# Four pairs of float32 projections computed with Strassen's seven block products, on one core

## The edit

The 8 chunks are taken as 4 pairs. With two token blocks, two chunks and the sum cut into halves of 8 feature tiles, a pair is a 2x2 by 2x2 product of blocks; it is computed with seven block products of 8 matmuls each, in the order 1, 5, 6, 3, 7, 2, 4, where it was eight block products' worth of matmuls. Products 1, 2 and 3 read weights as loaded; 5, 6, 7 and 4 read sums of weight blocks, which VectorE makes in four "forms" of four pieces (128x1024 elements each). VectorE also makes four sums of activation blocks, once, and combines the seven products with seven adds of 128x512 a pair. The side program's VectorE part becomes a generator: `beside(n)` executes its next n steps, waits included, between the forms and adds.

```diff
--- before.py
+++ after.py
...
-        def vector_program(v):
+        def vector_steps(v):
             v.wait_ge(vec_loaded, 64)
             for n in range(4):
                 v.wait_ge(loaded, 16 * (9 * min(n + 1, 2) + 6 * max(n - 1, 0)))
@@ -999,40 +999,79 @@
 
                     v.tensor_tensor(z[j][:, 1, :], z[j][:, 1, :], z[j][:, 2, :], ALU.add)
                     v.drain()
+                    yield
                     v.scalar_tensor_tensor(z[j][:, 1, :], z[j][:, 1, :], 0.5, z[j][:, 0, :], ALU.mult, ALU.subtract)
                     v.drain()
+                    yield
                     v.tensor_tensor(z[j][:, 1, :], z[j][:, 1, :], vec[:, j, :], ALU.mult)
                     v.drain()
+                    yield
                     v.tensor_tensor(z[j][:, 0, :], z[j][:, 0, :], z[j][:, 1, :], ALU.add)
                     v.drain()
+                    yield
                 v.tensor_tensor(kk[:, :], z[1][:, 0, :], vec[:, 3, :], ALU.mult)
                 v.drain()
+                yield
                 v.tensor_tensor(z[1][:, 1, :], kk[:, :], kk[:, :], ALU.mult)
                 v.drain()
+                yield
                 v.tensor_reduce(stat[:, 0, :], z[1][:, 1, :].rearrange("p (h c) -> p h c", h=NH), AX,
                                 ALU.add).then_inc(squared, 1)
+                yield
+                if n >= 2:
+                    for _pause in range(4):
+                        yield
 
                 v.wait_ge(rooted, n + 1)
                 v.tensor_scalar(stat[:, 2, :], stat[:, 1, :], 1e-12, None, ALU.max)
                 v.drain()
                 v.reciprocal(stat[:, 3, :], stat[:, 2, :])
                 v.drain()
+                yield
                 kk3 = kk[:, :].rearrange("p (h c) -> p h c", h=NH)
                 v.tensor_tensor(kk3, kk3, stat[:, 3, :].unsqueeze(2).broadcast_to([P, NH, HD]),
                                 ALU.mult).then_inc(done, 1)
-        return vector_program, gpsimd_program
+                yield
+                yield
+        return vector_steps, gpsimd_program
     return make
+
+
+PAIR_ORDER = (1, 5, 6, 3, 7, 2, 4)
+PAIR_SUMS = ("u2", "u4", "y01", "u3", "y11", "y00", "y10")
+PAIR_LOADS = ((0, 0), (0, 1), (1, 0), (1, 1), (1, 2), (1, 3), (0, 2), (0, 3))
...
+    def wait_freed(self, sp, i):
+
+        n, q = self.loads[i]
+        if not self.pair[n]:
+            if q < 3:
+                sp.wait_ge(self.quarter_read, 3 * self.plain_of[n] + q + 1)
+            else:
+                sp.wait_ge(self.tile_done, self.first[n + 1])
+            return
+        e = (q % 2 + 1) * self.half_pieces(n) - 1
+        if q // 2 == 0:
+            sp.wait_ge(self.piece_read, self.read_count(n, 1, e))
+            sp.wait_ge(self.piece_made, self.made_count(n, 1, e))
+        elif q // 2 == 1:
+            sp.wait_ge(self.piece_read, self.read_count(n, 7, e))
+        elif q // 2 == 2:
+            sp.wait_ge(self.piece_read, self.read_count(n, 3, e))
+            sp.wait_ge(self.piece_made, self.made_count(n, 3, e))
+        else:
+            sp.wait_ge(self.piece_read, self.read_count(n, 2, e))
+            sp.wait_ge(self.piece_made, self.made_count(n, 4, e))
...
+    def pair_units(self, pe, n, wait_tile_taken):
+
+        store, m = self.store, self.base + n
+        (w, _w1), (low, high), act_tile, wait_ready = self.jobs[n]
+        width, KT = w.shape[1], w.shape[0] // P
+        kq, per_half, load = KT // 4, store.half_pieces(m), store.load_of[m]
+        kp = kq // per_half
+        for product in PAIR_ORDER:
+            wait_ready(pe, product)
+            for j in range(len(low)):
+                self.wait_bank(pe, (product, n, j), wait_tile_taken)
+            for piece in range(store.pieces(m)):
+                half = piece // per_half
+                if product in (1, 3, 2):
+                    i = load + {1: 0, 3: 4, 2: 6}[product] + half
+                    store.wait_quarter(pe, i)
+                    src = store.quarter(i)
+                else:
+                    pe.wait_ge(store.piece_made, store.made_count(m, {5: 1, 6: 2, 7: 3, 4: 4}[product], piece))
+                    src = store.quarter(load + 2 + half) if product == 7 else self.form[half]
+                for j in range(len(low)):
+                    for kk in range(piece % per_half * kp, (piece % per_half + 1) * kp):
+                        k = half * kq + kk
+                        mm = pe.matmul(self.pair_bank(n, product, j), act_tile(product, k, j), src[:, kk, :width],
+                                       start=(k == 0), stop=(k == KT // 2 - 1))
+                        if kk == (piece % per_half + 1) * kp - 1 and j == len(low) - 1:
+                            mm.then_inc(store.piece_read, 1)
+                        yield
+
+    def make_form(self, v, n, form):
+
+        store, m = self.store, self.base + n
+        width, KT = self.jobs[n][0][0].shape[1], store.k_tiles(m)
+        kq, per_half, load = KT // 4, store.half_pieces(m), store.load_of[m]
+        kp = kq // per_half
+        earlier = [x for x in range(n) if self.pair[x]]
+        for piece in range(store.pieces(m)):
+            half = piece // per_half
+            ks = slice(piece % per_half * kp, (piece % per_half + 1) * kp)
+            w00, w01, w11, w10 = [store.quarter(load + 2 * x + half)[:, ks, :width] for x in range(4)]
+            made = self.form[half][:, ks, :width]
+            if form == 1:
+                store.wait_quarter(v, load + half)
+                store.wait_quarter(v, load + 2 + half)
+                if earlier:
+                    old = self.base + earlier[-1]
+                    same = store.pieces(old) == store.pieces(m)
+                    v.wait_ge(store.piece_read, store.read_count(old, 4, piece if same else store.pieces(old) - 1))
+                v.tensor_tensor(made, w01, w00, ALU.subtract).then_inc(store.piece_made, 1)
+            elif form == 2:
+                store.wait_quarter(v, load + 4 + half)
+                v.wait_ge(store.piece_read, store.read_count(m, 5, piece))
+                v.wait_ge(store.piece_made, store.made_count(m, 1, piece))
+                v.tensor_tensor(made, w11, made, ALU.subtract).then_inc(store.piece_made, 1)
+            elif form == 3:
+                v.tensor_tensor(w01, w11, w01, ALU.subtract).then_inc(store.piece_made, 1)
+            else:
+                store.wait_quarter(v, load + 6 + half)
+                v.wait_ge(store.piece_read, store.read_count(m, 6, piece))
+                v.tensor_tensor(made, w10, made, ALU.subtract).then_inc(store.piece_made, 1)
+            yield
+
+    def snap(self, act, n, product, j, to):
+
+        self.wait_product(act, n, product)
+        act.activation(to, self.pair_bank(n, product, j), ACT.Copy).then_inc(self.snapped, 1)
+
+    def sum_u2(self, v, n, j, p1, u):
+
+        self.wait_product(v, n, 6)
+        self.wait_snapped(v, n, 1, j)
+        v.tensor_tensor(u, self.pair_bank(n, 6, j), p1, ALU.add).then_inc(self.added, 1)
+
+    def sum_u4(self, v, n, j, u, p5, to):
+
+        self.wait_snapped(v, n, 5, j)
+        self.wait_added(v, n, "u2", j)
+        v.tensor_tensor(to, u, p5, ALU.add).then_inc(self.added, 1)
+
+    def sum_y01(self, v, n, j, u4):
+
+        self.wait_product(v, n, 3)
+        self.wait_added(v, n, "u4", j)
+        v.tensor_tensor(u4, self.pair_bank(n, 3, j), u4, ALU.add).then_inc(self.added, 1)
+
+    def sum_u3(self, v, n, j, u):
+
+        self.wait_product(v, n, 7)
+        v.tensor_tensor(u, self.pair_bank(n, 7, j), u, ALU.add).then_inc(self.added, 1)
+
+    def sum_y11(self, v, n, j, u3, p5):
+
+        self.wait_added(v, n, "u3", j)
+        v.tensor_tensor(p5, u3, p5, ALU.add).then_inc(self.added, 1)
+
+    def sum_y00(self, v, n, j, p1):
+
+        self.wait_product(v, n, 2)
+        v.tensor_tensor(p1, self.pair_bank(n, 2, j), p1, ALU.add).then_inc(self.added, 1)
+
+    def sum_y10(self, v, n, j, u3):
+
+        self.wait_product(v, n, 4)
+        v.tensor_tensor(u3, self.pair_bank(n, 4, j), u3, ALU.add).then_inc(self.added, 1)
...
+    STEPS = (5, 6, 3, 7)
...
+    def make(self, v, step):
+
+        n = len(self.low)
+        for j in range(n):
+            x00, x01, x10 = self.part(self.buffer, 0, self.low[j]), self.part(self.buffer, 1, self.low[j]), self.part(self.buffer, 0, self.high[j])
+            x11 = self.part(self.buffer, 1, self.high[j])
+            s1, s2 = self.part(self.sum_buffer, 0, self.sum_low[j]), self.part(self.sum_buffer, 1, self.sum_low[j])
+            s3, s4 = self.part(self.sum_buffer, 0, self.sum_high[j]), self.part(self.sum_buffer, 1, self.sum_high[j])
+            if step == 0:
+                v.tensor_tensor(s1, x10, x11, ALU.add).then_inc(self.made, 1)
+            elif step == 1:
+                v.wait_ge(self.made, j + 1)
+                v.tensor_tensor(s2, s1, x00, ALU.subtract).then_inc(self.made, 1)
+            elif step == 2:
+                v.wait_ge(self.made, n + j + 1)
```

(222 more changed lines are left out.)

## What the kernel has to compute

```python
h = jnp.concatenate([h_ctx, h_lat], axis=1)
(na_q, na_k, na_v, na_gate, pool_u, pool_gate, rw_r, rw_k, rw_v, rw_gate,
 rw_lw, rw_la, merge_logits) = jnp.split(h @ w_in, IN_SPLIT_POINTS, axis=-1)
...
y_na = neighbourhood_attention(lpart(q), lpart(k), lpart(v), cpart(k), cpart(v), na_rpb)
...
# rwkv_features, before the scan:
r, k, v = (z + m * (centred_neighbour_mean(z) - z) for z, m in (...))
kk = to_heads(k * k_k, RWKV_HEADS)
kk = kk / jnp.maximum(jnp.sqrt(jnp.sum(kk * kk, axis=-1, keepdims=True)), 1e-12)
```

## Where the time went without the edit

| What | Value |
|---|---|
| median of three runs | 3971.77 us |
| the profiled execution, its span | 3972.9 us |
| TensorE (PE) busy | 3748.5 us, 94% of the span |
| VectorE (DVE) busy | 1423.5 us, 36% |
| GpSimd (POOL) busy | 556.5 us, 14% |
| matmuls of the changed stage, first to last start | 2301.9 to 2521.2 us |
| mean granted TensorE clock | 0.984 |

### One profiled run, no edit

How to read it: one execution, slowest core, us unless ns; L and a number is a source line. 1 busy time by engine, 2 the same in 40 slices (tenths; PEclk the granted TensorE clock), 3 DMA queues, 4 the chain that set the end, 5 groups by cost and what they waited for, 6 DMA issues and landing times. The chain is left out here.

```text
span 3972.9 us, 59313 instructions
## 1 busy us (share of the span) xinstructions
PE 3748.5 (94%) x25117; PEld 1884.2 (47%) x25117; DVE 1423.5 (36%) x2605; ACT 668.7 (17%) x1327; POOL 556.5 (14%) x797
## 2 busy tenths in 40 slices
PE   8799998999999999999999999998998889899998
PEld 1354443334544444554444444453346667665443
DVE  0399993352322214321100023445533334341411
ACT  0100001122211100331100000135532222221000
POOL 0011110121000001000000011441212333321100
PEclk9899999999999999999999999999999999999999
DMA  8778995982255556335555488638863333334762
GB/s 298 286 287 297 363 375 190 326 315 82 69 201 170 180 174 235 105 131 188 176 181 168 145 310 294 229 117 294 273 203 115 107 120 106 101 98 165 245 210 97
DMA packets 355527, 797.43 MB, mean 201 GB/s; under 512 B 26334, under 2 KB 62198, under 8 KB 350394
## 3 DMA queue, kind: packets, MB, share of 16 engines
q1 hardware_dynamic: 255696, 459.69, 34.7%
q0 software_dynamic: 72304, 272.53, 19.1%
q10 hardware_dynamic: 27266, 61.45, 4.0%
HBM read 685.37 MB, written 108.22 MB: 200 GB/s over the span
## 5 line engine op out<-in xcount | busy, mean ns | idle before, releaser
L1139 PE MATMUL gemm_a_g_ps<-store_w,turned 128*128 128x512 f32 (+1 forms) x1152 | 455.1, 557 | 2.4 <-PEq L205 2.4
L1139 PE MATMUL out_c_g_ps<-store_w,turned 128*128 128x512 f32 (+1 forms) x1024 | 399.3, 552 | 0.0
L839 DVE SCALAR_TENSOR_TENSOR pmods_acc<-pmods_w,cond,pmods_acc 128x512 f32<-128x512 f32 x540 | 384.3, 748 | 25.5 <-DMA pmods_w<-in_w_mod 1.3
L1139 PEld LDWEIGHTS gemm_a_g_ps<-store_w,turned 128*128 128x128 f32 x1152 | 208.4, 190 | 248.5 <-issue 248.5
L2532 PE MATMUL scan_g_ps<-store_w,turned 64*64 64x512 f32 x2048 | 292.5, 613 | 21.6 <-issue 14.0
L1139 PEld LDWEIGHTS out_c_g_ps<-store_w,turned 128*128 128x128 f32 x1024 | 184.5, 190 | 213.8 <-issue 213.8
L1139 PE MATMUL att_a_g_ps<-store_w,turned 128*128 128x512 f32 x512 | 240.2, 599 | 7.0 <-ACT outlet_stage L2280 4.2
L1139 PE MATMUL gemm_hq_g_ps<-store_w,turned 128*128 128x512 f32 x512 | 220.0, 592 | 1.7 <-PEq L3363 1.7
L1139 PE MATMUL out_a_g_ps<-store_w,turned 128*128 128x512 f32 x512 | 220.6, 592 | 0.9 <-ACT turned L1499 0.9
L1139 PE MATMUL out_a_g_ps<-store_w,turned_c 128*128 128x512 f32 x512 | 220.2, 592 | 0.0
L1139 PE MATMUL feat_g_ps<-store_w,turned 128*128 128x512 f32 x384 | 182.4, 624 | 14.6 <-ACT outlet_stage L1815 12.4
(11 more groups left out here) (441 smaller groups left out, 4795.4 us busy)
## 6 DMA issues: line engine op xcount, KB each, us to landing
store_w<-in_w_in SPq DMA_DIRECT2D x160, 1024.0 KB, 5.7
pmods_w<-in_w_mod POOLq DMA_DIRECT2D x40, 2048.0 KB, 12.7
store_w<-in_a_w_in SPq DMA_DIRECT2D x48, 1024.0 KB, 12.5
store_w<-in_c_w_in SPq DMA_DIRECT2D x48, 1024.0 KB, 5.1
mods_w<-in_w_mod SPq DMA_DIRECT2D x32, 1024.0 KB, 9.4
store_w<-in_a_w_out SPq DMA_DIRECT2D x32, 1024.0 KB, 5.0
scan_raw<-s_feat SPq DMA_DIRECT2D x112, 256.0 KB, 4.9
s_feat<-feat_o POOLq DMA_DIRECT2D x16, 1536.0 KB, 7.6
```

The lines of the kernel that those rows point to most:

```text
L839: v.scalar_tensor_tensor(a, src, x, a, ALU.mult, ALU.add)
L1139: mm = pe.matmul(to, lhs, self.store.slot[i % self.store.NS][:, k, :width], start=first, stop=last)
```

## Timing with the edit

Run time went up by 1.9%.

The kernel after took 4043.9 us, the median of four runs (4039.69 to 4047.89); the kernel before 3971.91 us, the median of four runs (3961.09 to 3976.0). The ratio is 1.0186, with a 95% interval from 1.0167 to 1.0205: 72 us slower.

What follows compares the result with a forecast made beforehand. TensorE was taken to bound the kernel where the change acts. The stage was summed as 192.5 + 21 + 22 + 3 + 40 = 279 us against 222, 57 longer, giving 4029 us, between 4003 and 4055.

Steps and rivals of the forecast that it cites:

- The removed matmuls: Changed stage on TensorE: seven eighths of 220.0 us of matmuls remain, 192.5 us, so 27.5 us are removed.
- The first pause: First pair, before product 6: form 2 stands behind the side program's first step, waiting for loads; about 21 us lost.
- The second pause: Start of the second pair: step 19 waits for block two's loads, taken as 27 us; costs about 22 us.
- The third pair: Third of the stage's four pairs: its end adds come late, losing about 3 us.
- The tail: Fourth pair, after TensorE is done at about 239 us: last 18 steps, adds and stores follow, some 40 us.
- The other side: Changed stage: loads land before TensorE runs out of products, tail hides, 27.5 us come through, 3944 us; faster by over 0.3%: 6%.

## Looking back

### Why the prediction was right

**The outcome.** I forecast 4029 us, between 4003 and 4055, and slower by over 0.3% with 90%; it is 4043.9 us. The main cause is the order of work on VectorE: its waits for the side program's loads stand ahead of weight sums that TensorE needs. With the same arithmetic on VectorE, done on scratch tiles so that it waits for none of the side program's loads and its results are left out, the kernel took 3965.7 us; with only the waits for the first block's loads put back in that kernel, 3994.4 us. The place of the three steps between form 1 and form 2 is not the cause by itself: with these steps moved behind form 4, the pauses stood ahead of product 5 instead, 67.5 us in all, and the kernel took 4056.7 us. Seven block products in place of eight save 27.5 us of matmuls; the two pauses of TensorE, the slow products behind them and the tail, its idle time between the last product and the next stage, cost 50.5 + 4.9 + 41.6 = 97 us, where the stage before had 1.6 us at its end.

| Term of the stage, us | forecast | measured |
|---|---|---|
| 28 block products | 192.5 | 192.4 (28 x 6.87) |
| pauses of TensorE | 21 + 22 + 3 = 46 | 23.9 + 26.6 = 50.5 |
| slow products behind the pauses | not in the sum | 4.9 |
| tail to the next stage | 40 | 41.6 |
| sum | 279 | 289.4 |

The stage before took 221.6 us, so the forecast was 57 us more and the trace shows 68. The terms do not miss alike: two pauses came out 7.5 us longer than forecast, the third, of 3 us, did not come, and the slow products had no term.

**The removed matmuls.** That seven eighths of the matmuls take seven eighths of 220.0 us was right. With the side program's steps all at the end, 27 products started in 185.5 us with no pause, so sums and adds by themselves cost TensorE nothing. The Trainium skill, page "VectorE: DVE Perf Modes", section "The perf-mode tier table", gives a float32 tensor_tensor of 2048 elements 2293 ns; an estimate for half as many is about 1.15 us, and the trace has 1.23 us for 128x1024.

**The first pause.** TensorE stood for 23.9 us ahead of product 6 of the first pair, which reads form 2. The mechanism was right: three steps of the side program stand between form 1 and form 2, and the first waits for loads. The size was a little short, 21 for 23.9 us. I took the loads as done 29 us into the stage, because a waiting TensorE frees fewer weight slots; they were done at 31.5, where in the kernel before it was 36.0. The DMA view of the first 37 us of the kernel after shows why (its first row is the busy share in 40 equal slices, in tenths):

```profile
DMA  9999999999999999999999999999999940000000
...
DMA packets 4738, 12.06 MB, mean 326 GB/s; under 512 B 321, under 2 KB 577, under 8 KB 4738
...
q0 software_dynamic: 1872, 6.82, 46.5%
q1 hardware_dynamic: 2578, 5.11, 36.5%
```

The engines were full for 32 of the 40 slices, to about 2333 us, and idle once the loads had landed. Beside 6.82 MB of the side program (q0), 5.11 MB of weights (q1) still moved, though only two new quarters of 1 MB were issued: the rest had been issued before the stage began. In the same 37 us of the kernel before, where TensorE did not wait, five quarters were issued and 7.22 MB of weights moved. This agrees with the Trainium skill, page "Trainium Kernel Development and Optimization", section "Key Constraints": transfers issued from different engines run on the same 16 DMA engines and interleave.

**The second pause.** TensorE stood for 26.6 us ahead of product 6 of the second pair, behind VectorE's wait for block two's loads. This was also right in kind, and 22 for 26.6 us in size. VectorE waited 29.0 us, where I had taken 27, which is 2.0 of the 4.6 us; the forecast does not split the rest. Before, this wait was 34.6 us, and it cost nothing, because TensorE did not depend on VectorE there.

**The third pair.** I expected 3 us, its last adds coming late and the next form 1 behind them, and there was no pause. Block three's first step came 22 us after block two's last, with sums for TensorE made in between, so VectorE waited for only 5.2 us. The next form 1 began at 2505.6 us and product 5, which reads it, at 2510.3 us without a wait.

**The tail.** The forecast was 40 us, and 41.6 were measured. The last side block's loads could start only after the stores of the block before. VectorE waited 30.2 us for them, of which the last 12.2 us fell behind TensorE's last product, and 29.4 us of steps, adds, stores and the barrier followed. That the sum came so close is partly luck: the forecast had block three finished at 220 us, its successor's loads 26 us later and TensorE's end at 239 us, so 7 us of waiting and some 33 of work; block three was finished at 230.3 us, the wait was 30.2 us and TensorE's end came at 248.2 us. Before, the same chain ended beside the matmuls: its last result came at 2512.9 us, TensorE's last matmul ended at 2521.8 and the next stage began at 2523.4, 10.5 us behind that result and not the 12 that I had read, which is counted from the start of the last instruction. With no wait for side loads on VectorE the tail was still 21.7 us: steps spread over the whole stage leave block three's last step late, and with it the last block's loads and stores. So the load waits make both pauses and about half of the tail. That the spread of the steps makes the rest is read from that trace, where GpSimd waited 29.0 us for block three's last step; no run put this step earlier. That the chain of the kernel before, being as long as its stage, would by itself have eaten most of the 27.5 us is read from its trace and was not run.

**What the sum left out.** It had no term for TensorE's clock. The granted clock was 0.60 and 0.55 on average over the windows of the two pauses. Around the end of the first one the windows are:

```profile
2322.00:2341.30 19.30, 0.00 (x1) 0.03 (x1) 6.19 (x6) 0.00 (x0) 0.00 (x0) 0.50 0.59 234
2341.30:2345.00 3.70, 3.70 (x5) 1.63 (x6) 3.70 (x4) 0.00 (x0) 0.00 (x0) 0.50 0.00 0
...
2347.00:2350.20 3.20, 3.20 (x8) 1.33 (x7) 3.20 (x4) 0.00 (x0) 0.00 (x0) 1.00 0.00 0
```

In the idle stretch the granted clock had fallen to 0.50, the level of 1.2 GHz. It was still 0.50 when product 6 began (2341.3 us), and 1.00, the level of 2.4 GHz, before that product ended. The product after each pause took 8.9 and 9.7 us from its start to the next one's, instead of 6.9: 4.9 us together. The next stage's first 20 matmul records took 11.1 us, where they took 8.8 us before: 2.3 more. The Trainium skill, page "TensorE: Matmul & The Clock Gate", section "Part 1: The HAM clock gate", states that an idle TensorE runs at 1.2 GHz and a busy one at 2.4 GHz; the windows agree with both levels.

**The other side.** I named as the strongest way to a faster kernel that the loads land before TensorE runs out of products and that the tail hides, 3944 us. The loads did not land in time. Taking the load waits off VectorE removed the pauses but not the tail, and gave 3965.7 us, no less than the 3961.3 us of the kernel before in the runs beside it. That 3944 needs both is consistent with this; a kernel with a shorter side chain was not run.

After the stage the two traces differ by 3.4 us, of which 2.3 are the slow first matmuls of the next stage, and ahead of it by 1.6 us. What is left of both stays open and is well within the scatter between runs of one kernel (18 us).

### What to carry to other kernels

Before an idle engine gets work that the bottleneck engine needs, look at what it already waits for: a static interleaving can turn its waits into waits of the bottleneck, as it did here with two of VectorE's four waits for side loads. VectorE was 36% busy before, and what mattered was not that share but waits of 26 to 35 us between blocks in its order. Look also at whether a side chain already ends with the stage, as here, where each block's loads start only after the previous block's stores from the same tiles: as these traces read, work taken from the bottleneck then brings little until the chain is shorter too. With the waits off VectorE, the stage got 6 us shorter of the 27.5 us removed; no run shortened the chain.

### What I had not expected of the hardware

- A pause costs more than its length. After 23.9 and 26.6 us of idle time, at a granted clock of 0.60 and 0.55, the first block product took 8.9 and 9.7 us instead of 6.87 us. When only the waits for the first block's loads were put back, the pause grew by 22.6 us and the stage by 25.2 us.
- The side program's first loads came only 4.5 us sooner when TensorE stood: 31.5 us into the stage instead of 36, because weights issued earlier shared the full DMA engines with them (5.11 MB of weights by the end of that stretch, 7.22 MB before).
- With no other transfers beside them, in the kernel whose side program ran behind all products, the waits between blocks were still 24.7, 20.8 and 17.9 us. The chain's own stores and loads, 7.87, 6.29 and 5.24 MB, kept the DMA engines at mean shares of 0.82, 0.79 and 0.76 over them. The wait for block two grew with what moved beside its 7.87 MB: 24.7 us with nothing, 29.0 us with 1.54 MB of weights in the kernel after, and 37.9 us with 6.25 MB where the three early steps had been moved behind form 4.
